# Rope scores of cached pages on Pool instead of TensorE, and a new order of ScalarE's work, in the page loop of a hybrid layer

### What is the reference?

```python
def mla_scores(q_nope, q_pe, k_nope, k_pe):
    s = jnp.einsum('bqhd,bkhd->bhqk', q_nope, k_nope).astype(F32) \
        + jnp.einsum('bqhr,bkr->bhqk', q_pe, k_pe).astype(F32)
    return s * MLA_SCALE

def mla_sample_attention(q_nope, q_pe, c_new, kpe_new, ckv_pool, kpe_pool, page_table, p):
...
    def page_step(carry, phys):
        c_blk = ckv_pool[phys]
        kp_blk = kpe_pool[phys]
        s = mla_scores(q_nope, q_pe, mla_keys(c_blk, p), kp_blk)
        return update(carry, s, c_blk), None
```

### What was edited?

The rope scores of a page are computed on Pool, with no turning: per group of four pages, the rope keys (token rows) are multiplied with each head's query, spread over all rows (8 operations of 128x128), the upper 32 elements are added to the lower 32 (4 operations of 128x128), and VectorE sums the remaining 32 in one reduction of 128x512 at eight fixed slots of the sample. TensorE spreads the next sample's rope queries over all rows with four products of 64 columns, and ScalarE copies them out. There is one buffer of rope keys instead of two: a group's load waits until Pool has used the group of the sample before. Pool takes five groups ahead of the next sample's keys, two behind them, and one after the keys' low part. ScalarE rounds page n+2 ahead of squaring page n's products, with a wait for those products. The paired rope queries and their two transfers ahead of the loop are gone; the queries are turned into rows there instead.

```diff
-    kpage = [at(A_C + 16384 + r * 2048, PAGES, RO) for r in range(2)]
+    kpage = at(A_C + 16384, PAGES, RO)
...
         for g in groups:
+            if rope_of is not None:
+                sp.wait_ge(rope_mul, rope_of + (g + 1))
...
-    kturn = [at(A_L + n * 128, 128) for n in range(2)]
+    qrope = [at(a, H, RO) for a in (A_L, A_C + 18432)]
+    rope_prod = at(A_C + 18688, GROUP * H, RO)
+    rope_part = at(A_C + 19712, GROUP * H, RO // 2)
+    rope_score = at(A_C + 20224, PAGES, H)
...
+    ROPE_AHEAD = 5
+    SLOT_ROPE = (9, 11, 13, 17, 19, 23, 25, 29)
...
             load_pages(sp, 0, 0, GROUPS_C[1:])
-            load_pages(sp, 0, 1)
-            with sp.Fori(1, NB // 2) as i:
+            load_pages(sp, 0, 1, rope_of=0)
+            for i in range(1, NB // 2):
                 for r in range(2):
 
                     sp.wait_ge(b_pv, 2 * i + (r - 1))
-                    load_pages(sp, i, r)
+                    load_pages(sp, i, r, rope_of=i * (2 * ROPE_GROUPS) + (r - 1) * ROPE_GROUPS)
...
-                nc.tensor.transpose(bank[1][:, 2 * P:3 * P], kpage[r][:, n:n + 2, :].rearrange("p n w -> p (n w)"), ident)
...
-                nc.tensor.matmul(bank[4 + r][:, n * H:(n + 2) * H], kturn[n // 2 % 2], qpcur[r], start=True, stop=True)
...
                 for h in range(H):
-                    last = nc.tensor.matmul(bank[4 + q][:, h * HD:(h + 1) * HD], pick4[:, h:h + 1].broadcast_to([NB * H, P]), urow, start=True, stop=True)
+                    nc.tensor.matmul(bank[4 + q][:, h * HD:(h + 1) * HD], pick4[:, h:h + 1].broadcast_to([NB * H, P]), urow, start=True, stop=True)
+                for h in range(H):
+                    last = nc.tensor.matmul(bank[5 - q][:, h * RO:(h + 1) * RO], pick4[:, h:h + 1].broadcast_to([NB * H, P]), qprow, start=True, stop=True)
                 last.then_inc(w_row, 1)
...
-            def take_rope(g, p):
-
-                act.wait_ge(p_t, g + 2)
-                nc.scalar.activation(kturn[p % 2], bank[1][:, 2 * P:3 * P], ACT.Copy).then_inc(p_kt, 1)
-
             def take_high(g, n):
 
                 act.wait_ge(p_t, g + 1)
+                if g >= 2:
+                    act.wait_ge(p_k, g - 1)
...
+                        take_high(g + 2, n)
                         squares(i, r, n)
-                        take_high(g + 2, n)
-                        if n % 2 == 0:
-                            take_rope(g + 2, n // 2 + 1)
...
+            def rope_scores(b, r, g):
+
+                k = b * ROPE_GROUPS + g
+                pool.wait_ge(c_in[r][g], (b // 2 + 1) * 32 * GROUP)
+                if g == 0:
+                    pool.wait_ge(w_rowt, b + 1)
+                if k:
+                    pool.wait_ge(rope_half, k)
+                p4 = rope_prod.rearrange("p (n h) w -> p n h w", h=H)
+                for m in range(0, GROUP, 2):
+                    for h in range(H):
+                        last = nc.gpsimd.tensor_tensor(p4[:, m:m + 2, h, :], kpage[:, g * GROUP + m:g * GROUP + m + 2, :], row(qrope[r][:, h, :], P, 2, RO), ALU.mult)
+                last.then_inc(rope_mul, 1)
+                pool.wait_ge(rope_mul, k + 1)
+                if k:
+                    pool.wait_ge(rope_sum, k)
+                for m in range(GROUP):
+                    part = slice(m * H, (m + 1) * H)
+                    last = nc.gpsimd.tensor_tensor(rope_part[:, part, :], rope_prod[:, part, 0:32], rope_prod[:, part, 32:64], ALU.add)
+                last.then_inc(rope_half, 1)
+
...
+                    for g in range(ROPE_AHEAD):
+                        rope_scores(b, r, g)
                     next_keys(b, 1 - r)
+                    for g in range(ROPE_AHEAD, ROPE_GROUPS - 1):
+                        rope_scores(b, r, g)
+                    next_keys_low(b, 1 - r)
+                    rope_scores(b, r, ROPE_GROUPS - 1)
...
+            def sum_rope(b, n):
+
+                if n in SLOT_ROPE:
+                    g = SLOT_ROPE.index(n)
+                    k = b * ROPE_GROUPS + g
+                    dve.wait_ge(rope_half, k + 1)
+                    nc.vector.tensor_reduce(rope_score[:, g * GROUP:(g + 1) * GROUP, :].rearrange("p n h -> p (n h)"), rope_part, AX, ALU.add).then_inc(rope_sum, 1)
```

More of the change, by code:

```diff
@@ L236, in build_in @@
     qabs = keep[:, 0:64].rearrange("p (b k h) -> p b k h", b=NB, k=2)
-    qps = keep[0:RO, 64:96].rearrange("p (b h) -> p b h", b=NB)
+    qps = keep[0:RO, 64:96]
     snew9 = keep[:, 608:644].rearrange("p (b h) -> p b h", h=H)
@@ L240, in build_in @@
     osm = keep[:, 644:653]
-    qpair = keep[:, 660:724].rearrange("p (b a h) -> p b a h", b=NB, a=2)
+    qprow = keep[0:NB * H, 660:724]
     qgain = keep[:, 96:128]
@@ L1011, in _ @@
             nc.vector.tensor_scalar(qgain.rearrange("p (h b) -> p h b", h=H), b3(4, H, NB), g_qn, g_kn, ALU.mult, ALU.mult).then_inc(s3_q, 1)
-            nc.vector.tensor_copy(qps, b3(4, H, NB, p=RO, at=64).rearrange("p h b -> p b h")).then_inc(s3_e, 1)
+            nc.vector.tensor_copy(qps, bank[4][0:RO, 64:64 + H * NB]).then_inc(s3_e, 1)
             for a in range(2):
@@ L1141, in build_in, with load_pages @@
     cpage = [at(A_C + (1 - r) * 8192, PAGES, KL) for r in range(2)]
-    kpage = [at(A_C + 16384 + r * 2048, PAGES, RO) for r in range(2)]
+    kpage = at(A_C + 16384, PAGES, RO)
     GROUP = 4
     c_in = [[nc.alloc_semaphore(name=f"pages_in_{r}_{g}") for g in range(PAGES // GROUP)] for r in range(2)]
+    ROPE_GROUPS = PAGES // GROUP
     GROUPS_C = range(PAGES // GROUP)
-    def load_pages(sp, i, r, groups=GROUPS_C):
+    def load_pages(sp, i, r, groups=GROUPS_C, rope_of=None):
         for g in groups:
+            if rope_of is not None:
+                sp.wait_ge(rope_mul, rope_of + (g + 1))
             for n in range(g * GROUP, (g + 1) * GROUP):
@@ L1155, in load_pages @@
                 sp.dma_start(cpage[r][:, n, :], io["cache_mla_ckv"][0, bass.ds(phys, 1), :, :].rearrange("a p c -> (a p) c")).then_inc(c_in[r][g], 16)
-                sp.dma_start(kpage[r][:, n, :], io["cache_mla_kpe"][0, bass.ds(phys, 1), :, :].rearrange("a p c -> (a p) c")).then_inc(c_in[r][g], 16)
+                sp.dma_start(kpage[:, n, :], io["cache_mla_kpe"][0, bass.ds(phys, 1), :, :].rearrange("a p c -> (a p) c")).then_inc(c_in[r][g], 16)
     A_DT = 6144
@@ L1182, in build_in @@
     f_ss, f_gst, f_at = sem("feat_sample_squares"), sem("feat_dve"), sem("feat_act")
-    AT_PRODUCTS, AT_SUMS = (5, 6), 7
+    AT_PRODUCTS, AT_SUMS, AT_ROPE = (5, 6), 7, 17
+    k_rope = sem("first_rope_queries")
     A_L = A_C + 20480
-    kturn = [at(A_L + n * 128, 128) for n in range(2)]
+    qrope = [at(a, H, RO) for a in (A_L, A_C + 18432)]
+    rope_prod = at(A_C + 18688, GROUP * H, RO)
+    rope_part = at(A_C + 19712, GROUP * H, RO // 2)
+    rope_score = at(A_C + 20224, PAGES, H)
     square = [at(A_L + 256 + n * 512, 512) for n in range(2)]
@@ L1193, in build_in @@
     pmax = at(A_L + 2312, 12)
-    qpcur = [at(A_L + 2324 + n * 8, 2 * H) for n in range(2)]
     A_R = A_L + 2340
@@ L1238, in build_in @@
     k_mask, k_row, k_taken, k_mul, k_raw, k_high = (sem(f"first_keys_{x}") for x in ("row_masked", "row", "row_taken", "scaled", "turned", "high"))
-    p_w, pair_in = sem("pairs_cleared"), sem("pair_in")
     class LateFeatures:
@@ L1252, in loads @@
             load_pages(sp, 0, 0, GROUPS_C[:1])
[L1253 to L1256, removed]
             sp.wait_ge(f_out, 16 * (TAPS + NB))
@@ L1290, in products @@
                 pe.wait_ge(h_u, 3)
-                nc.tensor.transpose(bank[7][0:NB * H, 0:HD], uw, ident).then_inc(h_turned, 1)
+                nc.tensor.transpose(bank[7][0:NB * H, 0:HD], uw, ident)
+                nc.tensor.transpose(bank[7][0:NB * H, HD:HD + RO], qps, ident[0:RO, 0:RO]).then_inc(h_turned, 1)
+            if n == AT_ROPE:
+                pe.wait_ge(f_ln, 2 * H)
+                for h in range(H):
+                    last = nc.tensor.matmul(bank[6][:, h * RO:(h + 1) * RO], pick4[:, h:h + 1].broadcast_to([NB * H, P]), qprow, start=True, stop=True)
+                last.then_inc(k_rope, 1)
             if n == 4:
@@ L1345, in first_tap @@
                 nc.scalar.activation(wrow, bank[6][:], ACT.Copy).then_inc(k_taken, 1)
+            if n == AT_ROPE + 1:
+                act.wait_ge(k_rope, 1)
+                nc.scalar.activation(qrope[0].rearrange("p h w -> p (h w)"), bank[6][:, 0:H * RO], ACT.Copy)
             if n == 11:
@@ L1382, in step @@
                 st = late_chain[0] = Steps(dve, f_gst)
-                nc.vector.memset(qpair, 0.0).then_inc(p_w, 1)
                 nc.vector.tensor_tensor(usq, qgain, qgain, ALU.mult).then_inc(h_u, 1)
@@ L1417, in step @@
                 nc.vector.tensor_copy(urow, bank[7][0:NB * H, 0:HD])
+                nc.vector.tensor_copy(qprow, bank[7][0:NB * H, HD:HD + RO])
                 nc.vector.tensor_copy(pick4, pick[:, :, 0]).then_inc(k_mask, 1)
@@ L1491, in constant_wait @@
         eng.wait_ge(loop_ready, 1)
```

(17 more changed lines are left out.)

### What did one profiled run look like?

How to read it: one execution, slowest core, us unless ns; L and a number is a source line. 1 busy time by engine, 2 the same in 40 slices (tenths; PEclk the granted TensorE clock), 3 DMA queues, 4 the chain that set the end, 5 groups by cost and what they waited for, 6 DMA issues and landing times. The chain is left out here.

```text
span 1551.0 us, 28944 instructions
## 1 busy us (share of the span) xinstructions
PE 1459.8 (94%) x10382; PEld 1227.7 (79%) x10382; DVE 837.6 (54%) x1678; ACT 629.6 (41%) x1655; POOL 168.1 (11%) x227
## 2 busy tenths in 40 slices
PE   5999989899999999999999949998879999999998
PEld 5898954787777777777787728776559999999998
DVE  6486866566656565656565633667772333224221
ACT  5245435455555555555555521333233422223211
POOL 0000001021202020202020202243000000000000
PEclk9999969999999999999999968999899999999999
DMA  7122198233222232313131042336143233231331
GB/s 248 27 73 67 46 8 19 75 98 86 77 61 81 57 84 55 86 52 86 52 87 51 1 153 72 110 135 243 56 110 82 81 102 87 81 108 53 94 106 46
DMA packets 207649, 127.91 MB, mean 82 GB/s; under 512 B 66301, under 2 KB 193142, under 8 KB 207518
## 3 DMA queue, kind: packets, MB, share of 16 engines
q1 hardware_dynamic: 207526, 126.38, 32.5%
HBM read 120.05 MB, written 6.37 MB: 82 GB/s over the span
## 5 line engine op out<-in xcount | busy, mean ns | idle before, releaser
L1572 PE MATMUL bank<-keys_high,turned 128*128 128x512 f32 x1024 | 355.9, 408 | 1.4 <-DVE turned L1986 1.4
L1757 ACT ACTIVATE arena<-bank 128x512 f32<-128x512 f32 x256 | 153.3, 599 | 254.5 <-PE bank L1572 254.3
L1572 PEld LDWEIGHTS bank<-keys_high,turned 128*128 128x128 f32 x1024 | 192.6, 188 | 53.0 <-issue 4.1
L1986 DVE TENSOR_TENSOR turned<-bank,turned 128x256 fp32r<-128x256 f32 x258 | 109.2, 424 | 217.4 <-ACT turned L1750 217.0
L1572 PE MATMUL bank<-keys_low,turned 128*128 128x512 f32 x512 | 201.9, 394 | 0.0
L1992 DVE TENSOR_REDUCE arena<-arena 128x4 f32<-128x512 f32 x256 | 173.0, 676 | 0.0
L2821 PE MATMUL bank<-h_high,ffn_high 128*128 128x260 f32 x704 | 142.5, 284 | 3.0 <-DVE h_low L2897 3.0
L2821 PE MATMUL bank<-h_low,ffn_high 128*128 128x260 f32 x704 | 142.8, 284 | 0.0
L2821 PE MATMUL bank<-h_high,ffn_low 128*128 128x260 f32 x704 | 142.1, 284 | 0.0
L2821 PEld LDWEIGHTS bank<-h_high,ffn_high 128*128 128x128 f32 x704 | 109.4, 190 | 3.1 <-issue 3.1
L1572 PEld LDWEIGHTS bank<-keys_low,turned 128*128 128x128 f32 x512 | 96.6, 189 | 16.9
(11 more groups left out here) (545 smaller groups left out, 2999.9 us busy)
## 6 DMA issues: line engine op xcount, KB each, us to landing
arena<-in_cache_mla_ckv SPq DMA_DIRECT2D x256, 128.0 KB, 2.0
arena<-in_ffn_w_gate SPq DMA_DIRECT2D x22, 512.0 KB, 4.1
arena<-in_ffn_w_up SPq DMA_DIRECT2D x22, 512.0 KB, 5.3
arena<-in_ffn_w_down SPq DMA_DIRECT2D x16, 704.0 KB, 4.8
arena<-in_w_in SPq DMA_DIRECT2D x16, 512.0 KB, 4.0
arena<-in_cache_mla_kpe SPq DMA_DIRECT2D x256, 32.0 KB, 1.8
arena<-in_x_prompt SPq DMA_DIRECT2D x8, 512.0 KB, 7.0
arena<-in_w_mix_out SPq DMA_DIRECT2D x2, 2048.0 KB, 11.8
```

The costliest lines, as they stand in the source:

```text
L1572: last = nc.tensor.matmul(bank[2 + n % 2][:], t[:, (2 * part + k) * P:(2 * part + k + 1) * P], w[wpart][:, k, :], start=(m == 0), stop=(m ...
L1757: nc.scalar.activation(square[n % 2], keys[:], ACT.Square)
L1986: nc.vector.tensor_tensor(t[:, KL:2 * KL], bank[n % 2][:, 0:KL], t[:, 0:KL].bitcast(F32), ALU.subtract).then_inc(p_e, 1)
```

### What were the times without the change?

| what | value |
|---|---|
| time, median of 3 runs | 1552.14 us (1550.53 to 1552.78) |
| the profiled execution | 1552.77 us, span 1551.0 us |
| busy over the span | PE 94%, DVE 54%, ACT 41%, POOL 11% |
| stretch 531 to 608 us (in the page loop) | PE 75.83, DVE 46.56, ACT 40.33, POOL 12.68 us of 77; clock 1.00 |
| TensorE's turning of page blocks waits for VectorE's low part (L1539 on L1986), 300 to 900 us | 7.1 us in 17 waits |
| ScalarE waits for the products (L1757 on L1572), 300 to 900 us | 243.7 us in 219 waits |

### Faster or slower?

Run time went up by 3.3%.

The changed kernel takes 1604.07 us (median of 4, 1598.34 to 1609.56) against 1552.46 us: ratio 1.0332, 95% interval 1.0293 to 1.0372, slower by 51.6 us. The forecast was 1526 us.

A forecast was written before the change was run, and what follows sets the result against it. TensorE was taken to bound the kernel where the change acts: 32 us less, 7 more, 3 less make 28 us, with 2 given back for VectorE's waits for Pool, so 1526 us, range 1516 to 1543 us.

The forecast's parts named there:

- TensorE bounds the loop: In the page loop, 531 to 608 us, TensorE is busy 75.8 of 77 us; what leaves its queue leaves the end.
- TensorE's work shrinks by 32 - 7 = 25 us: Per page pair, rope product and key turning go, 32 us less over 128 pairs; query-spreading products add 7 us.
- Rounding ahead of squaring gives 3 us: VectorE's residual comes earlier, removing TensorE's short waits before the second page's turning, 7.1 us, partly hidden: 3 us less.
- Pool's new work is off the path if it keeps up: Per sample, 39 us of new rope operations beside Pool's 12.7 us, in about 74 us, stay off the path.
- VectorE has room for its new sums: VectorE gains 8 reductions of 0.68 us per sample, 5.4 us, and has room.
- The strongest way to the other side: Pool falls behind, VectorE waits 1 us in each of 64 sums, TensorE stalls: 36 us slower, 1588 us; slower 0.10.
- Contention in memory: One way Pool could fall behind, making VectorE's sums late: 36 us slower, 1588 us; chance of slower by over 0.2% 0.10.

### Why was the prediction wrong?

The forecast was faster by 26 us; the kernel became slower by 52 us. The main cause: two short pieces of Pool's work, a copy of a 32x4 mask and the norm of the delta net's output, came too late for TensorE once per sample each, because they stood behind the new rope groups in Pool's queue. TensorE waited 21.0 + 24.2 = 45.2 us for them. Behind these waits its granted clock fell from 1.00 to as low as 0.50, which lost another 34.1 us in the stretch 300 to 880 us (length times one minus the granted clock, summed). With both pieces moved ahead of rope groups and all of Pool's work kept, the kernel took 1537.07 us instead of 1604.07 and was faster than before (ratio 0.9901, 0.9876 to 0.9925). With the mask alone moved it took 1572.96 us, with the norm alone 1573.93 us.

- **TensorE bounds the loop.** Right. Taking away waits of TensorE shortened the kernel in every run, by more than the waits themselves.
- **TensorE's work shrinks by 32 - 7 = 25 us.** The step was right and a little too small. A pair of pages without a wait took 4.10 us before and 3.81 us after; about 0.28 us on 128 pairs is 36 us, where the forecast had 32. The narrow query rows took about 1 us per sample, as forecast, so 29 us go. The loop's length agrees: with both pieces moved it takes 592.9 us against 608.4, with 6.9 us of clock and 9.1 us of waits of TensorE for VectorE that the kernel before did not have, so 15.5 + 6.9 + 9.1 = 31.5 us of work are gone. The 2 to 3 us between the two are not assigned.
- **Rounding ahead of squaring gives 3 us.** The size was right for the loop: alone in the kernel before, the new order shortened it by 3.5 us, and the whole kernel by 6 us (ratio 0.9962, 0.9947 to 0.9977). The mechanism was half of it: the waits before the second page's turning fell from 7.1 to 1.5 us, but 6.2 us of new ones came before the page's products, and of TensorE's waits for VectorE counted on products 5.9 us became 3.3. In the changed kernel the waits before the turning were 7.5 us; what the new order is worth there was not measured.
- **Pool's new work is off the path if it keeps up.** This step failed. It compared sums: 39 us of new work beside 12.7 us in 74 us. The sums held, and VectorE's rope sums waited only 6.3 us for Pool. What the step left out is which of Pool's outputs TensorE needs, and at what moment. The norm's inputs come in slot 27 and its result is due in slot 30; the forecast did not look at what stands in Pool's queue then. In the changed kernel the last rope group and a copy were there, and TensorE waited 3.0 us.
- **VectorE has room for its new sums.** By sums, right; by place, not quite. Its rope sum of slot 17 (0.67 us) stands ahead of a copy of 0.16 us that TensorE needs for the next sample's keys. With both of Pool's pieces moved, TensorE waited there 5.3 us in 7 waits of up to 0.8 us, against 0.7 us in 4 before, and all 6.9 us that the clock lost in the loop from 300 us on lie behind four of these waits. This is read from the timeline; no run moved that sum.
- **The strongest way to the other side** was a late rope sum holding VectorE, 1588 us. The direction and the shared buffer were in it, but the victim was wrong. The one buffer between Pool and VectorE held Pool, not VectorE: the fifth group's additions wait for the sum of slot 17, and the mask due in slot 18 stands behind them. With ten of twelve Pool operations per group left out and the mask still behind these additions, Pool idled 8.29 us ahead of them, TensorE still waited 1.33 us, and the kernel took 1553.49 us; with the mask early as well, 1536.07 us.
- **The clock was not priced.** The forecast read 1.00 in the loop and took it as given. In the stretch after one wait of 3.0 us products of 512 columns started 0.43 us apart instead of 0.23 us. The Trainium skill, TensorE: Matmul & The Clock Gate, Part 1, gives the two levels as 1.2 and 2.4 GHz, and 427 and 216 ns between such products; the trace agrees, its 0.23 us being a little above the faster figure. The same part puts the penalty of the ramp under 1% of a typical span. It says so of one warm-up. Here the clock was lost again after each wait, and 34.1 us are 2.1% of 1600.7, so the measurement decides otherwise.
- **Contention in memory**, a rival that the forecast named and the runs tested, is not the cause. With the waits for Pool gone, all of Pool's work or a sixth of the rope groups' differ by 1 us (1537.07 against 1536.07), and a pair of pages without a wait lasts 3.81 us with either. The Trainium skill, Perfetto Trace Analysis, Optimizing Scalar/DVE Operations, warns that the two engines share a port, so that moving work between them might not help. No cost of it that reaches the kernel's time shows here beyond about 1 us.

What stays open: with both pieces moved the kernel is still 11 us above the forecast. 6.9 us of that are clock, and 9.1 us are TensorE's waits for VectorE, of up to 1.0 us each: 4.6 us at the products that spread the rows for the next sample's keys, and 4.5 us before the second page's turning, most of which came with the move of the norm and of the last sum (7.0 us there, against 3.3 in the changed kernel and 2.5 before). That the waits bring about the loss of clock was not tried by itself. At the keys' products the change also put 16 narrow products where 8 had been, so there the wait and the narrow work cannot be told apart.

### What carries over to other kernels?

When bulk work goes to an engine that has slack, list the short pieces that the bound engine takes from that queue, with the moment each is due, and put the bulk behind them; the busy share of the helper says nothing on this. The same list is needed for an engine that only gets a small share of the new work, as VectorE's sum of 0.67 us ahead of a due copy shows. A buffer handed to and fro between two engines ties the helper's whole queue to the other's slots, so nothing that is due soon belongs behind such a hand-over. Price a wait of a saturated TensorE at nearly twice its length where the clock falls behind it: here 40.2 us of waits in the stretch 300 to 880 us came with 34.1 us lost to the clock.

### What did the runs show of the hardware?

- The length of a wait alone does not say whether the clock falls. In the kernel before, from 300 to 880 us, with no wait of TensorE for another engine above 0.52 us, the clock stayed at 1.00. It fell after each of the 14 waits of 2.6 to 3.3 us for the mask and the norm in the changed kernel, and after each of the 8 waits of 1.3 to 1.7 us for the mask with little work on Pool. But with ScalarE's new order alone a wait of 1.34 us, followed by products of 512 columns, left it at 1.00, and so did all 14 waits of about 1.0 us before the turning of a second page in the two kernels with the norm early. Waits of 0.73 to 0.78 us stand before the 16 narrow products (of 128 and 64 columns) that spread the rows for the next sample's keys, in the three kernels with the mask early; the clock fell behind 13 of these 21. With both moves it was 4 of 7, the waits being alike. Two waits behind which the clock stayed at 1.00, the first in the kernel with ScalarE's order alone, the second with both moves:

```profile
598.57 0.50 PE L1572 MATMUL bank<-keys_high,turned 128*128 128x512 f32 x1 [1.34 <-DVE turned L1988]
```

```profile
660.55 0.33 PE L1552 MATMUL bank<-con,arena 128*128 128x128 f32 x1 [1.01 <-DVE turned L2024]
```

The stretch around the second, and those behind three waits at the keys' products (at 543.35, 619.02 and 694.51 us), with both moves:

```profile
544.00:548.00 4.00, 4.00 (x34) 3.46 (x33) 0.96 (x3) 0.87 (x2) 2.60 (x5) 0.72 0.35 106
620.00:624.00 4.00, 4.00 (x31) 3.43 (x30) 0.83 (x2) 0.87 (x2) 2.60 (x4) 0.61 0.37 108
660.00:664.00 4.00, 3.45 (x22) 2.76 (x23) 2.15 (x6) 2.92 (x14) 0.45 (x2) 1.00 0.48 120
...
698.00:702.00 4.00, 4.00 (x38) 3.15 (x38) 2.67 (x6) 2.29 (x8) 4.00 (x5) 1.00 0.39 95
```

- A product on VectorE of 128x256 with both operands in SBUF took 1.04 us in the kernel before when it ran beside Pool's copy of 128x768, and 0.43 us without it:

```profile
499.38 0.83 POOL L1869 COPY arena<-arena 128x768 f32<-128x768 f32 x1
499.45 1.04 DVE L1966 TENSOR_TENSOR arena<-arena 128x256 f32<-128x256 f32 x1
...
882.68 0.43 DVE L1966 TENSOR_TENSOR arena<-arena 128x256 f32<-128x256 f32 x1
```

The Trainium skill, SBUF — State Buffer, SBUF: two separate sides, calls the pair that the two engines share an exclusive lock, held for a whole instruction, and counts VectorE operations with two SBUF inputs among those that take it. These lines agree. In the changed kernel, beside Pool's new operations of 0.42 us and the keys' low part, 16 products of this shape took 0.46 to 0.75 us, at most 0.33 us more than alone. VectorE's reductions with one SBUF input took 683 ns beside the full rope work against 676 before.
